# One normalisation in place of two between the halves of a two-block network, on one core of Trainium2

## The diff under test

The final RMS norm and the input norm become one. While a half of the last combine is added, VectorE multiplies the row by the final weight and sums it; ScalarE squares both the row and the weighted row; from the sums come a mean and a single scale for each token, and the rows are normalised with tokens on partitions, before they are turned by transposes. The last down products take the first half of the last combine between them. The 16 meta rows are loaded ahead of the first weights of the second block, normalised on 16 partitions during the last pair, ahead of VectorE's copy of the hidden rows, and turned by TensorE ahead of the down products. After the seam VectorE applies gain and bias while it reads PSUM, the high by high products of the first three weight tiles go feature tile by feature tile, and the low parts follow. The full-precision copy for later sums is read from `res`. The diff, cut to its core (`meta` is now laid out by rows, `final_norm` as one row):

```diff
             sp.wait_ge(gu_ps, 4 * NP)
+            sp.dma_start(meta, A["meta"]).then_inc(meta_in, 16)
+            sp.dma_start(lnin, A["ln_in"]).then_inc(in_ld, 16)
+            sp.dma_start(fn_row, A["final_norm"].partition_broadcast(P)).then_inc(fn_in, 16)
             for s in range(RAW):
                 sp.dma_start(E["low"][:, s * SLOT:(s + 1) * SLOT], A["wts"][W1N + WEN + s, :, :]).then_inc(arrived[s], 16)
-            sp.wait_ge(ye_ps, 2 * NP)
-            sp.dma_start(res[:, :, 0:NMETA], A["meta"].rearrange("p (k n) -> p k n", k=DK)).then_inc(in_ld, 16)
-            sp.dma_start(lnin, A["ln_in"]).then_inc(in_ld, 16)
-            sp.dma_start(fnw, A["final_norm"]).then_inc(fn_in, 16)
-            sp.wait_ge(dg_sb, TT)
+            sp.wait_ge(xt_ps, TT)
             sp.dma_start(tab2[:, 0:P], A["tab2"][:, 0:P]).then_inc(in_ld, 16)
-            sp.wait_ge(in_ld, 64)
+            sp.wait_ge(in_ld, 48)
+
+        @block.gpsimd
+        def _(pool):
+            pool.wait_ge(mt_sb, 1)
+            pool.wait_ge(ye_ps, 2 * NP)
+            nc.gpsimd.tensor_copy(res[:, :, 0:NMETA], meta_turned)
 
 ...
+            def last_combine(half):
+                i = NP - 1
+                pe.wait_ge(yl_sb, 2 * i + half + 1)
+                pe.wait_ge(wc_sb, i + 1)
+                pe.wait_ge(cb_sb, 8 * i + 4)
+                for t in range(TT):
+                    if t == 3 and not half:
+                        pe.wait_ge(mt_sb, 1)
+                    for x, part in enumerate((ye_hi, ye_lo)):
+                        last = nc.tensor.matmul(PS[:, 4 * half + t, :], wcur[:, t * P:(t + 1) * P], part[:, half * 512:(half + 1) * 512],
+                                                start=(x == 0), stop=(x == 1))
+                    last.then_inc(cb_ps, 1)
+
+            def turned_meta():
+                pe.wait_ge(mt_nz, 1)
+                for k in range(DK):
+                    last = nc.tensor.transpose(PS[:, 3, k * NMETA:(k + 1) * NMETA], meta[:, k * P:(k + 1) * P], C["ident"][0:NMETA, 0:NMETA])
+                last.then_inc(mt_ps, 1)
+
+            def down(i, last_pair=False):
                 for half in range(2):
                     for k in range(DK):
+                        if last_pair and half and k == 4:
+                            last_combine(0)
 ...
+                if last:
+                    turned_meta()
+                down(i, last)
 
             gather(0)
             each_pair(pe, pair)
-            combine(NP - 1)
+            last_combine(1)
+            pe.wait_ge(cb_sb, 8 * NP + 4)
             for t in range(TT):
-                pe.wait_ge(dg_sb, t + 1)
-                for half in range(2):
-                    if t == 3:
-                        pe.wait_ge(it_sb, half + 1)
-                    for i in range(4):
-                        k = half * 4 + i
-                        last = nc.tensor.matmul(PS[:, 2 + 2 * (t % 3) + half, i * P:(i + 1) * P], x1[:, t, k * P:(k + 1) * P], diag[:, t, :],
-                                                start=True, stop=True)
-                    last.then_inc(it_ps, 1)
+                pe.wait_ge(nz_sb, t + 1)
+                for k in range(DK):
+                    last = nc.tensor.transpose(PS[:, k, t * P:(t + 1) * P], xw[:, t, k * P:(k + 1) * P], C["ident"])
+                last.then_inc(xt_ps, 1)
 
 ...
+                if last:
+                    act.wait_ge(mt_va, 1)
+                    nc.scalar.activation(meta_scale, meta_scale, ACT.Sqrt).then_inc(mt_sd, 1)
+                else:
                     second_rows(i + 1)
 ...
+                    if last and half:
+                        for t in range(TT):
+                            squares(0, t)
 ...
+            def squares(half, t):
+                lo, hi = half * 512, (half + 1) * 512
+                if half == 0 and t == 0:
+                    act.wait_ge(ns_sb, 1)
+                act.wait_ge(xw_sb, 4 * half + t + 1)
+                nc.scalar.activation(spare, x1[:, t, lo:hi], ACT.Square, accum_out=x_sq[:, half, t:t + 1])
+                nc.scalar.drain()
+                nc.scalar.activation(spare, xw[:, t, lo:hi], ACT.Square, bias=shift[:, t:t + 1], accum_out=w_sq[:, half, t:t + 1])
+                nc.scalar.drain().then_inc(wq_sb, 1)
+
+            def deviation(n):
+                act.wait_ge(va_sb, n + 1)
+                nc.scalar.activation(scale[:, 2 * n:2 * n + 2], scale[:, 2 * n:2 * n + 2], ACT.Sqrt).then_inc(sd_sb, 1)
+
+            def first_split(x):
+                act.wait_ge(arrived[0], 16 * (base[0] + NE + 1))
+                at = slice(x * D, (x + 1) * D)
+                nc.scalar.activation(E["w_hi"][:, at], E["low"][:, at], ACT.Copy).then_inc(E["w_h"], 1)
             second_rows(0)
             each_pair(act, pair)
-            squares(0)
-            for t in range(1, TT):
-                squares(t)
-                deviation(t - 1)
-            deviation(TT - 1)
+            for x in range(3):
+                first_split(x)
+            squares(1, 0)
+            squares(1, 1)
+            squares(1, 2)
+            deviation(0)
+            squares(1, 3)
+            deviation(1)
 ...
+                if last:
+                    meta_normed()
+                else:
                     first_rows(i + 1)
                 dve.wait_ge(hd_ps, 2 * i + 1)
                 nc.vector.tensor_copy(hidT[:, 0:4, :].rearrange("p k n -> p (k n)"), PS[:, 6, :]).then_inc(hd_v, 1)
                 turned_weights(i)
+                if last:
+                    meta_features()
                 for half in range(2):
                     dve.wait_ge(ye_ps, 2 * i + (half + 1))
                     lo, hi = half * 512, (half + 1) * 512
 ...
+                    if last:
+                        low_rows(i, half)
+                        last_combined(half)
+                if not last:
+                    for half in range(2):
+                        low_rows(i, half)
+
 ...
+            def last_combined(half):
+                lo, hi = half * 512, (half + 1) * 512
+                n = 8 * (NP - 1) + 4 * half
+                if not half:
+                    dve.wait_ge(fn_in, 16)
+                for t in range(TT):
+                    dve.wait_ge(cb_ps, n + t + 1)
+                    x = x1[:, t, lo:hi]
+                    nc.vector.tensor_tensor(x, x, PS[:, 4 * half + t, :], ALU.add).then_inc(cb_sb, 1)
+                    dve.wait_ge(cb_sb, n + 4 + t + 1)
+                    nc.vector.tensor_tensor_reduce(out=xw[:, t, lo:hi], in0=x, in1=fn_row[:, lo:hi], scale=1.0, scalar=0.0, op0=ALU.mult, op1=ALU.add,
+                                                   accum_out=w_sum[:, half, t:t + 1]).then_inc(xw_sb, 1)
+                if not half:
+                    dve.wait_ge(xw_sb, TT)
+                    nc.vector.tensor_scalar(shift, w_sum[:, 0, :], -2.0 / D, None, ALU.mult).then_inc(ns_sb, 1)
+                    return
 ...
+            def normed(n):
+                two = slice(2 * n, 2 * n + 2)
+                dve.wait_ge(wq_sb, TT + 2 * n + 2)
+                nc.vector.tensor_tensor(scale[:, two], w_sq[:, 0, two], w_sq[:, 1, two], ALU.add)
+                nc.vector.tensor_tensor(low_term[:, two], x_sq[:, 0, two], x_sq[:, 1, two], ALU.add)
+                nc.vector.drain()
+                nc.vector.scalar_tensor_tensor(scale[:, two], scale[:, two], 1.0 / D, total[:, two], ALU.mult, ALU.subtract)
+                nc.vector.tensor_scalar(low_term[:, two], low_term[:, two], LN_EPS / D, LN_EPS * EPS, ALU.mult, ALU.add)
+                nc.vector.drain()
+                nc.vector.tensor_tensor(scale[:, two], scale[:, two], low_term[:, two], ALU.add).then_inc(va_sb, 1)
+                dve.wait_ge(sd_sb, n + 1)
+                nc.vector.reciprocal(scale[:, two], scale[:, two])
+                nc.vector.drain()
+                for t in (2 * n, 2 * n + 1):
+                    nc.vector.tensor_scalar(xw[:, t, :], xw[:, t, :], mean[:, t:t + 1], scale[:, t:t + 1], ALU.subtract, ALU.mult).then_inc(nz_sb, 1)
+
+            def meta_normed():
+                dve.wait_ge(meta_in, 16)
+                dve.wait_ge(xe_ps, 2 * NP)
+                nc.vector.reduce_sum(meta_sum, meta, AX.X)
+                nc.vector.drain()
+                nc.vector.tensor_scalar(meta_mean, meta_sum, 1.0 / D, None, ALU.mult)
+                nc.vector.drain()
+                nc.vector.tensor_scalar(meta, meta, meta_mean, None, ALU.subtract)
+                nc.vector.drain()
+                nc.vector.tensor_tensor_reduce(out=xw[0:NMETA, 0, :], in0=meta, in1=meta, scale=1.0, scalar=0.0, op0=ALU.mult, op1=ALU.add, accum_out=meta_sq)
+                nc.vector.drain()
+                nc.vector.tensor_scalar(meta_scale, meta_sq, 1.0 / D, LN_EPS, ALU.mult, ALU.add).then_inc(mt_va, 1)
+                dve.wait_ge(mt_sd, 1)
+                nc.vector.reciprocal(meta_scale, meta_scale)
+                nc.vector.drain()
```

(197 more changed lines are left out.)

12 lines of the change are left out of this document (1 added, 11 removed).

## The computation

```python
# end of the first block
ye = einsum('becf,efd->becd', silu(gate) * up, w_down) * gval
x = x + gt2 * scatter_add(ye, idx)
x = x * rsqrt(mean(x * x) + 1e-6) * final_norm            # RMS norm over 1024 features
# start of the second block
h = concat([meta, x])                                     # 16 + 512 rows
h = (h - mean(h)) * rsqrt(var(h) + 1e-5) * ln_in_g + ln_in_b
a, u = split(h @ ffn1_w13)                                # then silu(a) * u @ ffn1_w2, and so on
```

## Baseline

| what | value |
|---|---|
| time, median of 3 runs | 3065.85 us (3065.64 to 3071.27) |
| span of the profiled execution, which is its own time | 3068.8 us |
| TensorE busy | 2951.0 us (96%) |
| VectorE, ScalarE, GpSimd busy | 1685.5, 1211.2, 969.8 us |
| mean granted TensorE clock | 0.990 of full speed |
| stretch 1100 to 1120 us: TensorE busy, granted clock | 14.06 us, 0.91 |
| stretch 1120 to 1140 us: TensorE busy, granted clock | 15.77 us, 0.74 |

### One profiled run, no edit

The page is one execution under the profiler, slowest core; times in us unless marked ns, Lnnn a source line. Parts: engine busy times, 40 slices in busy tenths (PEclk is TensorE's granted clock), DMA queues, the critical chain, the costliest instruction groups (busy, mean ns, idle before and its releaser), DMA issues.

```text
span 3068.8 us, 58164 instructions
## 1 busy us (share of the span) xinstructions
PE 2951.0 (96%) x24214; PEld 2525.6 (82%) x24214; DVE 1685.5 (55%) x2762; ACT 1211.2 (39%) x2299; POOL 969.8 (32%) x687
## 2 busy tenths in 40 slices
PE   7999899989999979999999999999999999999998
PEld 5678788654444459999998999999999999889996
DVE  4257755632222256847483568557666465477583
ACT  3154423210000045535524546346454443374463
POOL 1030367100000024233563433344332365343332
PEclk9999999999999999999999999999999999999999
DMA  7541100379999952222221123232232222113321
GB/s 304 223 133 56 70 3 3 134 296 418 429 428 428 428 209 89 97 95 105 84 83 56 56 97 111 83 107 79 104 111 76 97 86 80 56 70 110 110 81 51
DMA packets 38516, 440.08 MB, mean 143 GB/s; under 512 B 6136, under 2 KB 6776, under 8 KB 12026
## 3 DMA queue, kind: packets, MB, share of 16 engines
q1 hardware_dynamic: 36824, 435.29, 36.2%
q10 hardware_dynamic: 1448, 1.31, 0.2%
HBM read 433.69 MB, written 2.11 MB: 142 GB/s over the span
## 4 chain that ended last, share of the span: by engine, by line
PE 58%; DVE 2%; ACT 2%; issue 1%; POOL 0%; DVEq 0%; ACTq 0%
PE PS L3189 23%; PE PS L3057 23%; PE PS L3054 4%; PE PS L3068 2%; PE PS L3590 2%; PE PS L2645 1%; PE PS L3625 1%; PE PS L2651 1%; PE PS L3608 1%; ACT w_hi L2986 0%; DVE t_lo L3160 0%; ACT h_hi L2867 0%; PE PS L2658 0%; ACT low L2870 0%; PE PS L3585 0%
## 5 line engine op out<-in xcount | busy, mean ns | idle before, releaser
L2999 POOL TENSOR_TENSOR w_lo<-low,w_hi 128x512 fp32r<-128x512 f32 (+4 forms) x310 | 629.7, 2037 | 1498.0 <-ACT w_hi L2986 1492.8
L2986 ACT ACTIVATE w_hi<-low 128x512 fp32r<-128x512 f32 (+3 forms) x670 | 485.6, 744 | 475.0 <-PE PS L3057 290.3
L3189 PE MATMUL PS<-t_hi,w_hi 128*128 128x264 f32 (+1 forms) x1152 | 327.1, 284 | 7.9 <-ACT low L3263 7.9
L3189 PE MATMUL PS<-t_hi,w_lo 128*128 128x264 f32 (+1 forms) x1152 | 327.6, 284 | 0.0
L3189 PE MATMUL PS<-t_lo,w_hi 128*128 128x264 f32 (+1 forms) x1152 | 326.2, 283 | 0.0
L3004 DVE TENSOR_TENSOR w_lo<-low,w_hi 128x512 fp32r<-128x512 f32 x360 | 258.4, 734 | 32.1 <-ACT w_hi L2986 30.9
L3189 PE MATMUL PS<-h_hi,w_lo 128*128 128x264 f32 (+1 forms) x864 | 244.8, 283 | 0.0
L3189 PE MATMUL PS<-h_hi,w_hi 128*128 128x264 f32 (+1 forms) x864 | 244.5, 283 | 0.4 <-issue 0.4
L3189 PE MATMUL PS<-h_lo,w_hi 128*128 128x264 f32 (+1 forms) x864 | 244.8, 283 | 0.0
L2232 PE MATMUL PS<-arena 128*64 128x512 f32 x1024 | 225.8, 594 | 13.7 <-DMA arena<-wts_dram 13.6
L3057 PE MATMUL PS<-g_hi,w_hi 128*128 128x264 f32 x1056 | 231.0, 286 | 1.2 <-DVE high L3451 1.2
(11 more groups left out here) (490 smaller groups left out, 6742.9 us busy)
## 6 DMA issues: line engine op xcount, KB each, us to landing
arena<-wts_dram SPq DMA_DIRECT2D x99, 2048.0 KB, 19.5
low<-wts_dram SPq DMA_DIRECT2D x77, 2048.0 KB, 7.8
arena<-wmod_dram SPq DMA_DIRECT2D x9, 2048.0 KB, 9.0
low<-wts_dram SPq DMA_DIRECT2D x12, 1536.0 KB, 6.4
arena<-na_bias_dram SPq DMA_DIRECT2D x16, 512.0 KB, 3.5
arena<-wts_dram SPq DMA_DIRECT2D x4, 1024.0 KB, 17.9
high<-tab_dram SPq DMA_DIRECT2D x1, 2225.0 KB, 30.1
arena<-x_cols_dram SPq DMA_DIRECT2D x1, 2048.0 KB, 8.6
```

Source lines behind the costliest of these rows:

```text
L2986: nc.scalar.activation(hi, raw, ACT.Copy).then_inc(w_h.sem, 1)
L2999: nc.gpsimd.tensor_tensor(lo, raw, hi.bitcast(F32), ALU.subtract).then_inc(w_lp.sem, 1)
L3189: last = nc.tensor.matmul(PS[:, b, 0:n], wt[wi][:, k, :], xs[xi], start=(i in (0, 1, 3) and k == 0 and j == 0), stop=(k == 3 and j == 2), ...
```

## On the chip

Run time went up by 0.53%.

The changed kernel takes 3084.4 us (median of 4 runs, 3082.69 to 3086.89) where the kernel before takes 3066.96 us beside it (4 runs, 3065.64 to 3071.27): 17.4 us more, a ratio of 1.0053 with a 95% interval of 1.0041 to 1.0065. The span of the profiled execution is 3080.9 us.

The account below looks back on a forecast made before the run. Weight loads filling the DMA engines bound the last pair up to the seam, then TensorE waits for norms. 28 us late less 12 gained is 16 slower, put at 14: 3080 us, 8 times in 10 between 3064 and 3091.

Parts of the forecast that it names:

- The main cause: Last pair: VectorE waits for the meta load before copying hidden rows; down products begin near 1108 instead of 1081.58 us.
- The load's delay: Meta load, issued at about 1079.2 us behind the table on one queue, lands no earlier than it, about 1100.
- The chain of meta operations: Six dependent VectorE operations on the meta rows before the hidden-row copy, about 7 us with ScalarE's table load.
- The other term of the delay: Last down products: four groups of 3.65 us, 2 us of combine, about 2.5 us of low clock, 19 us together.
- a low clock after the pause: In the last down products, after TensorE's pause: about 2.5 us, part of their 19 us.
- The gain behind the down products: From the end of the down products through the first three weight tiles: about 43 us instead of 55, gaining 12.
- The way named for a faster result: Meta load not queued behind chunks lands by 1080 us; down products lose some 3 us; about 3056 us; chance 0.17.

## Afterwards

### Why the prediction was right, and which terms were off

The prediction was 3080 us (3064 to 3091), slower, because VectorE would wait for the meta rows ahead of its copy of the hidden rows; measured were 3084.4 us, 17.4 more than the kernel before. The direction and its cause are as forecast. That the size is so near is in part luck: the gain was put 6.6 us too high (point 4), and about 4 us came back where nothing had been forecast (point 5); the two errors cancel in part.

Times below are counted from the last turn of the hidden rows (TensorE's last transposes ahead of the last pair's down products); the seam is the time from there to the end of the second block's first three weight tiles, the rest what follows it.

1. **The main cause holds.** The changed kernel puts a load of 64 KB behind a 2.2 MB table and the last weight chunks in one queue, and puts VectorE's wait for it ahead of the copy from which the last down products start. They begin at 28.5 us instead of 2.5, and end 27.5 us late (47.1 against 19.6). With the three small loads issued some 350 us earlier (at 724 us) and nothing else moved, the kernel took 3064.74 us instead of 3084.4, and the seam 75.1 us instead of 96.8. With one wait of that kind, for the table, put into the kernel before, and none of the new norm, it took 3090.96 us instead of 3068.69.

2. **The load's delay was read well from the trace before.** The table, issued 8.9 us ahead of the place of the meta load, had taken 30.1 us to land, at 21.3 us; the meta rows were said to land no earlier, and VectorE's work on them began at 22.1 us (1094.99 less 1072.90). Issued by ScalarE on another queue, at the same point (0.1 us after the last turn) and with the DMA engines as full, the load landed after 5.9 us instead of 22.0. The Trainium skill, page "DMA: Bandwidth & Descriptors", section "Queues, rings and completion order", says that each DMA engine takes one ring's descriptors in order and alternates between rings of different queues by packets; these two numbers agree with it.

3. **The chain of meta operations was put at 7 us and took 5.4.** The prediction counted six operations in it; the trace has seven of VectorE and a square root of ScalarE. ScalarE's load of its function table, 1.28 us, which was counted in the 7 us, had been done while VectorE waited:

```profile
1073.62 1.28 ACT L2360 ACT_TABLE_LOAD   x1
```

   The other term of the delay, 19 us for the down products with a combine between them, measured 18.6. Of it about 2.5 us were put down to a low clock after the pause, for which no row stood in the prediction; 48 of the products took 12.94 us where three groups of 3.65 make 10.95, 2.0 us more, after TensorE had stood idle for 25 us. From 1101 to 1103 us the granted clock was 0.50 of full speed (1.2 GHz), from 1107 to 1110 us 1.00 (2.4 GHz). In a kernel with the same instructions, and only the second block's operands moved by 32 bytes, they took 11.85 us after a pause as long, so this term differs from trace to trace. The stretch 1100 to 1110 us of the changed kernel as a whole (stretch: us, then PE, PEld, DVE, ACT, POOL busy with counts, granted clock, DMA share, GB/s):

```profile
1100.00:1110.00 10.00, 9.55 (x38) 3.63 (x40) 2.87 (x6) 0.00 (x0) 0.00 (x0) 0.68 0.41 171
```

4. **The gain behind the down products was put at 12 us and was 5.4.** From the end of the down products to the end of the first three weight tiles the prediction added up 43 us from single operations; it was 55.1 before and 49.7 after. The estimate had left out ScalarE's order: it squares all four tiles of the first half before it makes the high part of the second half, so that TensorE stands 9.05 us ahead of the second combine. VectorE began to scale that half at 1120.66 us, but ScalarE came to its high part only after 6.75 us of squares. Timelines of VectorE and ScalarE in the changed kernel:

```profile
1120.66 0.74 DVE L2460 SCALAR_TENSOR_TENSOR ye<-PS,arena 128x512 f32<-128x512 f32 x1
```

```profile
1120.79 0.63 ACT L2378 ACTIVATE spare<-arena 128x512 f32<-128x512 f32 x1 [8.40 <-DVE arena L2487]
...
1127.64 0.63 ACT L2371 ACTIVATE ye_hi<-ye 128x512 fp32r<-128x512 f32 x1
```

   With that order changed, on top of the early loads, the wait fell to 2.85 us, but the seam by 4.0 us only (75.1 to 71.1), because ScalarE's squares, 1.7 us for each half of a tile, then hold the normalisation itself. VectorE's timeline in that kernel:

```profile
1114.33 0.16 DVE L2502 TENSOR_TENSOR arena<-arena 128x2 f32<-128x2 f32 x1 [1.91 <-ACTq L2381]
```

   What makes up the other 2.6 us of the 6.6 was not found. So the single norm is worth nothing here as it stands: with the loads early its seam is 75.1 us against 74.7 before, as the 5.9 us saved behind the down products go to the meta operations, which delay the start of these by 5.4 us.

5. **About 4 us came back in a place that the prediction did not look at.** Behind the seam the changed kernel needs 1911.3 us and the kernel before 1915.0. With eight unused words put back ahead of the second block's operands, which restores their addresses and changes no instruction, the rest was 1915.3 us again, and the kernel took 3091.06 us, 22.3 more than the kernel before.

Seam +22.0 us, rest -3.8 (taken before rounding): 18.3 us by the traces, 17.4 by the medians. The way named for a faster result, a small load that does not queue behind the chunks, did not happen in this queue. What it would have given was put at 3056 us, with the down products 3 us late and the gain of 12 us; the kernel with early loads took 3064.74, with the down products ending 6.3 us late (25.9 against 19.6) and a gain behind them of 5.9.

### What to carry to other kernels

A small load that is wanted soon belongs ahead of the bulk in its queue, or, with less gain here (3075.31 us against 3064.74, with VectorE tied to one load more), on another queue. To estimate it, read from the trace when the load issued just before it landed: here the meta rows came right behind that one (1095.0 and 1093.5 us). Where an engine's program waits for such a load, everything behind it in that engine's order waits too, so put the wait behind the work from which the critical engine starts: with the meta rows early but gain and bias still late, VectorE waited 12.85 us behind its copy, and that cost 4.1 us of the seam. Moving the meta operations themselves behind the copy was not tried. Before two reductions are merged, count what the engine that does them will have queued between the halves.

### What was not expected of the hardware

The 672 products of one block (128 x 264, high and low parts) took 81.89 us in the three kernels whose second block has its operands where the kernel before has them, and 81.50 us in the five that have them 32 bytes lower, to the hundredth in each trace and in each of three layers: 121.9 against 121.3 ns a product, and some 4 us over the second block. In the last layer, where the products have 256 columns, the block took 79.57 us before and 79.50 after, almost no difference. Which operand it is, and why, was not tried.

A 64 KB load took 1.9 us with the DMA engines all but idle (a table over 128 partitions); the 64 KB of meta rows (16 rows) took 5.9 us on the other queue with the engines full, and 22.0 us behind the bulk in the same queue. The 8 KB of gain and bias took 10.6 us on the separate queue, longer than the 64 KB issued ahead of it.
